# Gate and up projections by Strassen's seven block products, in two passes of rows

**Profiler page.** The page is one execution under the profiler, slowest core; times in us unless marked ns, Lnnn a source line. Parts: engine busy times, 40 slices in busy tenths (PEclk is TensorE's granted clock), DMA queues, the critical chain, the costliest instruction groups (busy, mean ns, idle before and its releaser), DMA issues.

```text
span 1497.0 us, 23064 instructions
## 1 busy us (share of the span) xinstructions
PE 1450.3 (97%) x8862; PEld 1283.4 (86%) x8862; DVE 690.2 (46%) x1267; ACT 417.2 (28%) x1036; POOL 273.9 (18%) x428
## 2 busy tenths in 40 slices
PE   5999999999999989999999999999999999999996
PEld 4988887787878867778989899999999998989895
DVE  6326754665625245445452525344444434352516
ACT  4223445555546676533101010101000000101013
POOL 6324654443422121225000000000000000000002
PEclk8999999999999999999999999999999999999998
DMA  5321102100021023020411101011111110100003
GB/s 176 111 72 47 29 16 75 42 17 15 15 75 33 28 61 139 4 68 1 141 57 29 56 28 56 28 56 42 42 48 39 53 55 29 56 28 28 0 0 134
DMA packets 90480, 75.91 MB, mean 51 GB/s; under 512 B 5671, under 2 KB 83016, under 8 KB 90396
## 3 DMA queue, kind: packets, MB, share of 16 engines
q1 hardware_dynamic: 90412, 75.00, 16.3%
HBM read 64.06 MB, written 10.77 MB: 50 GB/s over the span
## 4 chain that ended last, share of the span: by engine, by line
PE 92%; DVE 3%; ACT 2%; POOL 1%; issue 1%; DMA 1%; SPq 0%; POOLq 0%; DVEq 0%; ACTq 0%
PE acc L799 26%; PE acc L801 25%; PE acc L800 24%; PE acc L946 6%; PE acc L970 3%; PE acc L1008 3%; PE acc L992 2%; PE acc L814 1%; PE acc L1116 1%; DVE low_z L1438 1%; DVE acc L1441 1%; DMA x_in<-in_x_prompt_dram 1%; PE acc L865 0%; PE acc L884 0%; POOL xlo L1655 0%
## 5 line engine op out<-in xcount | busy, mean ns | idle before, releaser
L799 PE MATMUL acc<-ohi,gu_hi 128*128 128x384 f32 (+1 forms) x1056 | 344.3, 326 | 1.8 <-issue 1.8
L801 PE MATMUL acc<-ohi,gu_lo 128*128 128x384 f32 (+1 forms) x1056 | 344.2, 326 | 0.0
L800 PE MATMUL acc<-olo,gu_hi 128*128 128x384 f32 (+1 forms) x1056 | 344.0, 326 | 0.0
L1318 ACT ACTIVATE silu<-acc 128x384 f32<-128x384 f32 (+1 forms) x66 | 31.2, 473 | 638.6 <-PE acc L801 638.6
L799 PEld LDWEIGHTS acc<-ohi,gu_hi 128*128 128x128 f32 x1056 | 198.2, 188 | 2.7 <-issue 2.2
L800 PEld LDWEIGHTS acc<-olo,gu_hi 128*128 128x128 f32 x1056 | 198.2, 188 | 0.4
L801 PEld LDWEIGHTS acc<-ohi,gu_lo 128*128 128x128 f32 x1056 | 198.2, 188 | 0.0
L1575 DVE TENSOR_TENSOR prod<-acc,silu 128x384 f32<-128x384 f32 (+1 forms) x66 | 35.3, 535 | 336.7 <-ACT silu L1318 336.7
L1595 DVE TENSOR_TENSOR x<-acc,x 128x512 f32<-128x512 f32 x198 | 134.5, 688 | 69.2 <-PE acc L801 64.4
L1646 POOL TENSOR_SCALAR meansq<-sumsq 128x1 f32<-128x1 f32 (+1 forms) x27 | 9.8, 364 | 800.6 <-ACT sq_junk L1144 768.6
L799 PE MATMUL acc<-xhi,win_hi 128*128 128x384 f32 (+1 forms) x384 | 133.4, 347 | 6.7 <-POOL xlo L1655 3.6
(11 more groups left out here) (207 smaller groups left out, 2441.2 us busy)
## 6 DMA issues: line engine op xcount, KB each, us to landing
win_raw<-in_w_in_dram SPq DMA_DIRECT2D x22, 512.0 KB, 3.9
gu_raw<-in_w_gate_dram SPq DMA_DIRECT2D x22, 512.0 KB, 3.9
gu_raw<-in_w_up_dram SPq DMA_DIRECT2D x22, 512.0 KB, 4.7
down_raw<-in_w_down_dram SPq DMA_DIRECT2D x22, 512.0 KB, 4.0
x_in<-in_x_prompt_dram SPq DMA_DIRECT2D x8, 512.0 KB, 6.8
wo_raw<-in_w_out_dram SPq DMA_DIRECT2D x8, 512.0 KB, 4.4
x<-in_x_prompt_dram SPq DMA_DIRECT2D x8, 512.0 KB, 5.5
out_dram<-k_rows SPq DMA_DIRECT2D x10, 256.0 KB, 2.2
```

The lines of the kernel that those rows point to most:

```text
L799: pe.matmul(out, a_hi, b_hi, start=first, stop=False)
L800: pe.matmul(out, a_hi, b_lo, start=False, stop=False)
L801: return pe.matmul(out, a_lo, b_hi, start=False, stop=last)
L1318: act.activation(silu[:, q % 2, 0:n], bank(2 * (q % 2), n), ACT.Silu).then_inc(silu_done, 1)
```

**Starting point.**

| | before |
|---|---|
| time, median of 3 runs | 1499.55 us (1500.45, 1497.45 and 1499.55) |
| span of the profiled execution, first to last instruction | 1497.0 us |
| PE busy | 1450.3 us (97%) |
| DVE busy | 690.2 us (46%) |
| ACT busy | 417.2 us (28%) |
| POOL busy | 273.9 us (18%) |
| share of PE in the chain that ended last | 92% |
| HBM traffic over the span | 50 GB/s |

**Reference program.**

```python
x = x + mix
xn = rms_norm(x, p['norm_ffn_g'][l])
gate = jnp.einsum('btd,df->btf', xn, p['w_gate'][l])
up = jnp.einsum('btd,df->btf', xn, p['w_up'][l])
x = x + jnp.einsum('btf,fd->btd', jax.nn.silu(gate) * up, p['w_down'][l])
...
return rms_norm(x, p['final_norm_g'])
```

**Change tried.** The 256 hidden columns of a trip and the 1024 model dimensions make a 2 by 2 matrix of blocks of 512 by 128; the rows are cut in two halves. The eight block products of gate, and the eight of up, become seven each, of 4 blocks of the model dimension (Strassen's scheme in the form with 4 weight sums, 4 sums of x and 7 sums of products). Because of memory the rows go in two passes over all 11 groups of hidden columns: rows of tiles 0 to 3 (two halves of 256 columns of moving data), then of tiles 4 to 8 (two halves of 288). Gate and up weights are loaded, summed and split in both passes. GpSimd makes the weight sums and the x sums, and 3 of the 7 sums of products ("joins"); ScalarE copies three products out of PSUM; VectorE adds the other four from PSUM. ScalarE makes the high parts that VectorE made, VectorE the low parts. The down products of a group stand between the gate and up products of the next one, at the places that `downs_after` lists. PSUM has six banks for products and two for down. In the program index `s` is 0 for gate and 1 for up, `k` is the product, `p` the pass and `i` the group.

```diff
+PASS_TILES = ((2, 3, 0, 1), (6, 7, 8, 4, 5))
+PASS_COLS = (256, 288)
+DOWNS = (8, 10)
...
+        w_hi = place_at(0, "w_hi", [P, 7, 4, P], F32R)
+        w_lo = place_at(3584, "w_lo", [P, 7, 4, P], F32R)
+        h_hi = place_at(7168, "h_hi", [P, 2, 640], F32R)
+        h_lo = place_at(8448, "h_lo", [P, 2, 512], F32R)
+        w_sum = place_at(9472, "w_sum", [P, 4, P])
...
+        w_raw = [place_at(21504, "w_raw0", [P, ND, 2 * P]), place_at(23552, "w_raw1", [P, ND, 2 * P])]
...
+        parts = [[place_at(31744 + 288 * (4 * k + q), f"part{k}{q}", [P, 288]) for q in range(4)] for k in range(2)]
...
+        PRODUCT_BANK = ((2, 3, 0, 1, 4, 5, 2), (3, 0, 1, 4, 5, 2, 3))
+        FIRST_BANK = ((2, 3, 0, 1, 6, 7, 2), (3, 0, 1, 6, 7, 2, 3))
...
+        def x_set(p, k):
+            n = PASS_COLS[p]
+            if k in (0, 1, 4, 5):
+                d = slice(0, 4) if k < 2 else slice(4, 8)
+                cols = x_cols(p, k in (1, 4))
+                return ohi[:, d, cols], olo[:, d, cols], raw_below[:, d, cols]
+            if (p, k) in ((0, 2), (1, 6)):
+                return extra_hi[:, :, 0:n], extra_lo[:, :, 0:n], extra_raw[:, :, 0:n]
+            d = slice(0, 4) if (p, k) in ((0, 3), (1, 2)) else slice(4, 8)
+            if p == 0:
+                return ohi[:, d, 512:768], ohi[:, d, 768:1024], raw_above[:, d, 768:1024]
+            return ohi[:, d, 0:n], olo[:, d, 0:n], raw_below[:, d, 0:n]
...
+        def w_part(s, k):
+            if k in (1, 2, 4):
+                return w_sum[:]
+            d = slice(0, 4) if k in (0, 3) else slice(4, 8)
+            return w_raw[s][:, d, P * (k in (3, 6)):P * (k in (3, 6)) + P]
...
+        def downs_after(p, s, k):
+            if p == 0:
+                where = [(0, k) for k in range(1, 7)] + [(1, 0), (1, 1)]
+            else:
+                where = [(0, 1), (0, 2), (0, 3), (0, 4), (0, 5), (0, 5), (0, 6), (1, 0), (1, 1), (1, 2)]
+            return [m for m, at in enumerate(where) if at == (s, k)]
...
+            def product(p, i, s, k, first):
+                if first:
+                    pe.wait_ge(w_split, 7 * s + k + 1)
+                else:
+                    pe.wait_ge(w_split, products_to(p, i, s, k))
+                if first and s == 0:
+                    pe.wait_ge(x_lo_ready, (3, 3, 4, 5, 5, 6, 7)[k])
+                    if k < 4:
+                        pe.wait_ge(x1_added, 15 + k)
+                    elif k == 4:
+                        pe.wait_ge(xg2_ready, 2 * NT - 2)
+                elif s == 0 and k < 2:
+                    pe.wait_ge(part_added, fours_to(p, i, 0, k - 1))
+                elif s == 1 and k in (0, 2):
+                    pe.wait_ge(part_copied, triples_to(p, i, 0, (2, 0, 3)[k]))
+                elif s == 1 and k < 6:
+                    pe.wait_ge(part_added, fours_to(p, i, 0, (0, 1, 0, 2, 3, 4)[k]))
+                if k == 6:
+                    pe.wait_ge(part_copied, triples_to(p, i, s, 1))
+                high, low, _ = x_set(p, k)
+                out = bank(product_bank(s, k, first), PASS_COLS[p])
+                for d in range(4):
+                    mm = split_product(out, w_hi[:, k, d], w_lo[:, k, d], high[:, d], low[:, d], d == 0, d == 3)
+                mm.then_inc(product_ready, 1)
...
-                    for c, (at, n) in enumerate(CHUNKS):
-                        q = 3 * k + c
-                        if first and k == 0:
-                            pe.wait_ge(xlo2_ready, (6, 12, 18)[c])
-                        if not (first and q < 2):
-                            pe.wait_ge(prod_done, i * 6 + (q - 1))
-                        if first and q < 4:
-                            pe.wait_ge(x1_added, 2 * NT)
-                        for s in range(2):
-                            if c == 0:
-                                pe.wait_ge(gu_split, i * 4 + (2 * k + s + 1))
-                            for d in range(ND):
-                                mm = split_product(bank(2 * (q % 2) + s, n), gu_hi[:, GU_POS[2 * k + s], d],
-                                                   gu_lo[:, GU_POS[2 * k + s], d], ohi[:, d, at:at + n],
-                                                   olo[:, d, at:at + n], d == 0, d == ND - 1)
-                        mm.then_inc(gu_ready, 1)
...
+            def group(p, i):
+                for s in range(2):
+                    for k in range(7):
+                        product(p, i, s, k, False)
+                        for m in downs_after(p, s, k):
+                            down(p, m, downs_to(p, i, m - DOWNS[p] - 1), quarters_to(p, i, 0), i * 2 + 22 * p)
...
+            with pe.Fori(2, NG) as i:
+                group(0, i)
+            for m in range(DOWNS[0]):
+                down(0, m, downs_to(0, NG - 1, m - 1), quarters_to(0, NG, 0), 2 * NG)
...
+            def high_slot(s, k, done, sums):
+                if 1 <= k < 5:
+                    act.wait_ge(w_summed, sums((0, 1, 3, 2, 4)[k]))
+                act.wait_ge(product_ready, done)
+                act.copy(w_hi[:, k], w_part(s, k)).then_inc(w_hi_ready, 1)
...
+            def high_h(p, i, q, first):
+                f, right = h_place(q)
+                act.wait_ge(prod_done, quarters_to(p, i, q + 1))
+                if not first:
+                    act.wait_ge(down_ready, downs_to(p, i, 0))
+                ins = act.copy(h_hi[:, f, 256 * right:256 * right + 256], parts[0][q][:, 0:256])
+                if p:
+                    ins = act.copy(h_hi[:, f, 512 + 32 * right:544 + 32 * right], parts[0][q][:, 256:288])
+                ins.then_inc(h_hi_ready, 1)
...
+            def group(p, i, first, last):
+                n = PASS_COLS[p]
+                for s in range(2):
+                    for k in range(7):
+                        act.wait_ge(product_ready, products_to(p, i, s, k))
+                        if k in (0, 1, 3):
+                            q = (2, 0, None, 3)[k]
+                            if not first:
+                                act.wait_ge((h_ready, prod_done)[s], quarters_to(p, i, -1 if k == 0 else 0))
+                            act.copy(parts[s][q][:, 0:n], bank(product_bank(s, k, first), n)).then_inc(part_copied, 1)
+                        if s == 0 and k >= 5:
+                            for q in ((0, 1), (2, 3))[k - 5]:
+                                if q == 0:
+                                    act.wait_ge(part_joined, triples_to(p, i, 0, 3))
+                                else:
+                                    act.wait_ge(part_added, fours_to(p, i, 0, q + 1))
+                                part = parts[0][q][:, 0:n]
+                                act.activation(part, part, ACT.Silu).then_inc(silu_done, 1)
+                        if s == 1 and k == 6:
+                            high_h(p, i, 0, first)
+                            high_h(p, i, 1, first)
+                        if not (last and s == 1):
+                            if k == 0:
+                                act.wait_ge(raw_loaded[1 - s], i * 16 + (176 * p + 16 + 16 * s))
+                            high_slot(1 - s, k, products_to(p, i, s, k),
+                                      lambda c: i * 8 + (88 * p + 4 * s + 4 + c))
+                        if s == 1 and k in (3, 4):
+                            if k == 3:
+                                act.wait_ge(down_loaded, i * 32 + (352 * p + 32))
+                                if not first:
+                                    act.wait_ge(down_ready, downs_to(p, i, 0))
+                            act.copy(dn_hi[:, k - 3], down_raw[:, k - 3]).then_inc(dn_hi_ready, 1)
...
+                high_h(p, i, 2, first)
+                high_h(p, i, 3, first)
...
+            def low_slot(s, k, done):
+                dve.wait_ge(w_hi_ready, done)
+                dve.tensor_tensor(w_lo[:, k], w_part(s, k), w_hi[:, k].bitcast(F32), ALU.subtract).then_inc(w_split, 1)
...
+            def add_down(p, m, ready, before):
+                j, half = PASS_TILES[p][m // 2], m % 2
+                dve.wait_ge(down_ready, ready)
+                if before is not None:
+                    dve.wait_ge(y_added, before)
+                part = x1[:, j, 512 * half:512 * half + 512]
+                dve.tensor_tensor(part, bank(6 + m % 2), part, ALU.add).then_inc(y_added, 1)
...
+            def low_h(p, i, q):
+                f, right = h_place(q)
+                part = parts[0][q]
+                dve.wait_ge(h_hi_ready, quarters_to(p, i, q + 1))
+                ins = dve.tensor_tensor(h_lo[:, f, 256 * right:256 * right + 256], part[:, 0:256],
+                                        h_hi[:, f, 256 * right:256 * right + 256].bitcast(F32), ALU.subtract)
+                if p:
+                    at = 512 + 32 * right
+                    ins = dve.tensor_tensor(h_hi[:, f, at + DEC:at + DEC + 32], part[:, 256:288],
+                                            h_hi[:, f, at:at + 32].bitcast(F32), ALU.subtract)
```

(228 more changed lines are left out.)

358 lines of the change are left out of this document (197 added, 161 removed).

**Effect.** The kernel now needs 8.5% more time.

The changed kernel takes 1623.35 us (median of 4 runs, 1622.9 to 1634.0) where the kernel before takes 1498.5 us (4 runs, 1495.13 to 1500.45). The ratio is 1.0848, 95% interval 1.0813 to 1.0883: slower by 8.5%, some 125 us.

A forecast was written before the change was run, and what follows sets the result against it. The prediction took TensorE to bound the SwiGLU loop: 1499.5 less 53 us of matmuls, plus 66 us of waits and 5 us where the passes meet, gave 1517; it forecast 1515 us, range 1480 to 1550.

The forecast's parts named there:

- TensorE's saving: Gate and up matmuls: 47.4 us a trip before, 42.6 us over both passes after; eleven trips save 53 us.
- Where TensorE would wait: End of each group: next group's product k=1 needs a bank VectorE frees; first down product needs two low parts of h.
- VectorE's work alone: After up's product 4, VectorE has some 7.5 us of work against TensorE's 5.8 us of products: 1.6 us lost a group.
- The size of the waits: Waits at the end of each group: about 3 us for each of 22 groups, 66 us.
- links of a chain: GpSimd's third weight sum and two joins, with ScalarE's copy, hold product 4's add 2 us in pass one, 0.7 in two.
- The beginning and the seam: Where the passes meet and x is summed and split: some 5 us added.
- The way to the other side: GpSimd's chain runs ahead, only VectorE's 1.6 us a group stay, 35 us: 1487 us; chance of over 0.2% faster 0.30.

**Why the prediction was wrong.**

The direction was right and the size was not: 1515 us was forecast, within 1480 to 1550, and 1623 us was measured.

**Main cause.** VectorE's instructions whose two inputs both lie in on-chip memory (SBUF) stand still while GpSimd runs an instruction that reads there. The change put GpSimd's sums of weights and of products where VectorE's queue ends each of the 22 groups (11 groups of hidden columns in two passes), and TensorE waits for the end of that queue. With GpSimd's weight sums and joins cut to one column the kernel took 1519.2 us in place of 1623.4; with GpSimd kept busy in the same places but writing constants in place of reading, it took 1540.5 us. So GpSimd's sums cost 104 us, and some 80 of them go with its reading. In a group of pass two, 40.9 us long and 37.3 with the fills, three entries of that queue were longer than alone: a low part of the weights by 0.7 us, a low part of the down weights by 0.6 and a pair of silu-by-up products by 1.8, together 3.1 of the 3.6 us. Over the loop the products took 0.98 and 0.90 us on average in place of 0.42 and 0.45, the low parts of the down weights 1.50 in place of 1.22, those of the raw gate and up weights 0.84 in place of 0.68: 40 x 0.56 + 40 x 0.45 + 40 x 0.28 + 161 x 0.16 = 77 us of standing still, though not all of it need be on TensorE's path. The Trainium skill's page "SBUF — State Buffer", section "Who interferes with whom", states that a VectorE instruction with two SBUF inputs contends with a GpSimd instruction that reads SBUF and not with one that only writes. Both runs and the traces agree with that rule, and so do VectorE's adds with one input in PSUM, which kept their 0.45 us.

**TensorE's saving: right.** The forecast took 0.120 us for a matmul of 256 columns and 0.133 for one of 288, and 53 us saved. With all side work cut to one column, a group took 31.16 us in pass one and 35.11 in pass two, 66.3 us for a trip that took 71.0 before: 52 us over eleven. Strassen's scheme gave TensorE its full saving, and the loss came from elsewhere.

**Where TensorE would wait: right.** The forecast named the next group's second gate product, which needs a bank that VectorE frees, and the first down product behind h. In a group of pass two TensorE stopped for 0.99 and 2.24 us at these two, and for 1.74 us at the first gate product, which waits for the same queue of VectorE one add earlier. Without GpSimd's sums a group was 2.1 us longer than its matmuls in pass one and 1.8 in pass two, where the forecast had 1.6 for VectorE's work alone.

**The size of the waits: wrong, the step that failed.** The forecast put "about 3 us for each of 22 groups, 66 us". A group was longer than its matmuls by 5.8 us in pass two (40.9 less 35.1) and by 7.4 to 9.7 us in pass one (38.5 to 40.9 less 31.2). The changed kernel is 151 us above the one with all side work of the groups at one column. The forecast counted GpSimd only as links of a chain and priced VectorE by durations of the loop before, in which GpSimd was idle; nothing in it let the two slow each other. Its 3 us are what is left when the two do not: with GpSimd writing constants in place of reading, a group was 3.8 us longer than its matmuls in pass one and 2.2 in pass two, 3.0 on average, and GpSimd as a link of the chain made 1.7 and 0.4 us of that, where the forecast had 2 and 0.7. So the links were priced about right and the holding, some 80 us, was missing. One more wait, which moved two of GpSimd's weight sums behind the end of the group and shortened nothing, brought VectorE's pair of products there from 2.62 to 0.81 us, the group of pass two from 40.9 to 39.05, and the kernel to 1589.8 us (ratio to before 1.061 in place of 1.085).

**The beginning and the seam: mis-sized.** The forecast gave them 5 us. With all side work of the groups at one column the kernel took 1472.2 us, where 1499.5 - 53 + 5 = 1451.5 stood in the forecast's sum: about 20 us more. TensorE waited 4.6 us ahead of its first gate product there, 9 us in the first group and 5 where the passes meet (the seam), and ran at a granted clock of 0.83 and 0.86 between 700 and 740 us, where the kernel before ran at 1.00. In the changed kernel the wait at the seam is 16.9 us. GpSimd's three sums of x (3.6, 2.6 and 2.8 us) are part of it: they hold two products and one low part on VectorE for 8.35 us that take 1.5 us otherwise.

**The way to the other side**, by which the kernel would have come out faster, took for granted that GpSimd's chain might run ahead and leave VectorE's wait alone, 1487 us. With the sums away it came to 1519 us, so even without GpSimd's share the kernel is not faster than before, by 20 us. TensorE had 52 us of 1499, 3.5%, to gain and its loop had no slack at the end of a group.

**What stays open.** In pass one four groups took 40.6 to 40.9 us at a granted clock of 0.87, and five took 38.5 to 38.6 us at clocks from 0.91 to 1.00; the four make some 9 us. In the group from 799 to 840 us the clock was 0.50, the lower of its two levels, from 816 to 824 us, after a stop of 3.41 us. The group from 921 us had the same stop, 3.42 us, and kept 1.00, so what decides it is not shown. Slower matmuls are free where they fill a wait: the stops were 3.42, 1.14 and 2.10 us in a group at 1.00 and 3.42 and 0.93 us in one at 0.91, and both took 38.5 us.

How the gains of single cuts overlap was not settled either. The low parts of the down weights at one column gave 31 us and the joins at one column 24 us, both less than forecast. Eleven and ten groups of these kernels ran at clocks of 0.91 to 0.96 and took about 1.5 us longer than those at 1.00. As an estimate, with such groups set right there (17 and 15 us) and in the changed kernel (9 us), the gains would be 39 and 30 us, where 55 and 48 had been expected.

**What to carry to other kernels.**

Work that is moved to GpSimd is not free for VectorE: before adding it, look which VectorE instructions with two SBUF inputs run at that moment, count them as longer by what is left of GpSimd's instruction, and place GpSimd's work where VectorE has slack or reads PSUM. Here moving two of eight weight sums a group gave 34 us back. When a scheme saves TensorE a few per cent by adding side work, add up the busiest engine's work for the shortest stretch in which TensorE has nothing else to do, here the end of a group, rather than over the whole loop: VectorE's 61% of the span said nothing about it.

**What the runs showed of the hardware that was not expected.**

- The holding goes both ways, and a held instruction waits for the end of the other's: a low part that takes 0.68 us alone started 0.45 us into a sum of GpSimd of 1.29 us and ended 0.55 us after it. GpSimd's first weight sum took 2.19 us beside a low part of VectorE and 1.29 us alone; a 288-column product on VectorE, 0.45 us alone, took up to 1.54 us beside sums in the groups of pass two.
- A fill of memory by GpSimd did not slow VectorE: low parts of the raw weights, low parts of the down weights and 288-column products took 682, 1217 and 448 ns beside fills, 683, 1218 and 449 ns with GpSimd's sums at one column.
- Matmuls of 256 columns with a new weight tile each: a group of 168 such and 48 of 512 columns took 31.16 us, just as the distances of 0.120 and 0.23 us from the kernel before give it; weight loads did not show.
